# Routing stage and expert start-up: order of the place copies, and where the second expert's weights are loaded

### Which function is being tuned?

```python
order = jnp.argsort(e_flat)                  # (token, choice) pairs by expert
slot_tok = ...                               # block slots -> tokens
xb = x_pad[slot_tok].reshape(n_blocks, MOE_BLOCK, D)
def expert_block(args):
    e, x_blk = args
    hidden = jax.nn.silu(x_blk @ exp_w_gate[e]) * (x_blk @ exp_w_up[e])
    return hidden @ exp_w_down[e]            # 1024 -> 512 -> 1024
yb = lax.map(expert_block, (block_expert, xb))
y = yb.reshape(n_slots, D) * slot_gate[:, None]
out = jnp.zeros((T + 1, D)).at[slot_tok].add(y)[:T]
return rmsnorm(x + out, ln_f_g)
```

### What was edited?

A 16 KB per partition block (`late`) now holds routing's normalized rows, gains and transposed rows, and its four parts are reused: once they are dead, the second expert's gate weights are loaded into it. Another block (`early`, later the two result tiles) takes the first half of the second expert's up weights during routing. Of the first expert's down weights the second half is loaded after the first gather. At the start of `experts` SyncE then asks for the third and fourth experts' weights in an order written out by hand, and its loop starts at the second pass. In GpSimd's loop the places are copied ahead of the names and the gather, and no longer behind them. `d_lo` and `d_hi` swap their addresses; eviction waits also for the split of the up weights in `early`, and the first down split for that of the gate weights in `late`. Declarations and slices that only follow from this are left out.

```diff
         with ExitStack() as c:
             tiles = expert_tiles(k, c, cat, raw, high, lower)
-            with ExitStack() as c2:
-                tables = mix_and_route(k, c2, c, cat, in_parts, tiles, wo, router, gf, retire)
-            experts(k, c, tables, tiles, in_parts, gf, gf_in, x1, ya, yb)
+            with ExitStack() as c1:
+                late = sb("late", [P, KF, D], F32, c1)
+                c2 = c1.enter_context(ExitStack())
+                tables = mix_and_route(k, c2, late, cat, in_parts, tiles, wo, router, gf, retire)
+            experts(k, c, late, tables, tiles, in_parts, gf, gf_in, x1, ya, yb)
 
 
...
     scattered, more_in = ([sem(f"e_{n}{j}") for j in range(2)] for n in ("scattered", "more"))
     nothing = sb("nothing", [1, 4], F32, c)
-    return w, parts, x_g, who, lists, who_made, gathered, (w_d, d_in, scattered, more_in, nothing)
+    early = sb("early", [P, 2, D], F32, c)
+    place = early[:].rearrange("p a n -> p (a n)").rearrange("p (k n) -> p k n", n=FF)
+    block_e = sb("block_e", [P, LISTS], I32, c)
+    block_row = sb("block_row", [P, LISTS], I32, c)
+    halves = sb("halves", [P, 2], I32, c)
+    second = ((block_e, block_row, halves), [sem(f"e_second_gate_in{m}") for m in range(2)], place, sem("e_second_up_in"))
+    return w, parts, x_g, who, lists, who_made, gathered, (w_d, d_in, scattered, more_in, nothing, early, second)
 
 
...
 
 
-def mix_and_route(k, c, out_c, cat, cat_parts, tiles, wo, router, carry, retire):
+def mix_and_route(k, c, late, cat, cat_parts, tiles, wo, router, carry, retire):
 
 
...
         k[n] for n in ("nc", "sb", "sem", "ps", "a", "ident", "ones", "V", "A", "G"))
     MB = LISTS
-    block_e = sb("block_e", [P, MB], I32, out_c)
-    block_row = sb("block_row", [P, MB], I32, out_c)
-    halves = sb("halves", [P, 2], I32, out_c)
-    weights, parts, x, who, lists, who_made, gathered, (w_d, d_in, scattered, more_in, nothing) = tiles
+    weights, parts, x, who, lists, who_made, gathered, (w_d, d_in, scattered, more_in, nothing, early, second) = tiles
+    block_tables, second_gate_in, second_up, second_up_in = second
+    block_e, block_row, halves = block_tables
+    second_gate = [late[:, 2 * m:2 * m + 2].rearrange("p a n -> p (a n)").rearrange("p (k n) -> p k n", n=FF) for m in range(2)]
     (w_g, wg_dram, g_in), (w_u, wu_dram, u_in) = weights["g"], weights["u"]
     (g_hi, g_lo, ghi, glo), (u_hi, u_lo, uhi, ulo) = parts["g"], parts["u"]
...
     cat_hi, cat_lo = cat_parts
     sq = sb("sq", [P, D], mybir.dt.bfloat16, c)
-    h2 = sb("h2", [P, 2, D], F32, c)
-    g2 = sb("g2", [P, D], F32, c)
-    x1T = sb("x1T", [P, KD, P], F32, c)
+    spaces = late[:]
+    h2, g2 = [spaces[:, 0], spaces[:, 3]], spaces[:, 1]
+    x1T = spaces[:, 2].rearrange("p (k n) -> p k n", n=P)
     wr, rb, g2c, router_in = router
     logits = sb("logits", [P, NT, LOGITS], F32, c)
...
     last = len(batches) - 1
     NB = max(t1 - t0 for t0, t1 in batches)
-    blank = h2[:].rearrange("p a n -> p (a n)")[:, 0:SLOT_ROWS * 4 // P]
+    blank = spaces[:, 2:4].rearrange("p a n -> p (a n)")[:, 0:SLOT_ROWS * 4 // P]
     rows = carry[:, 0:NT * 8].rearrange("p (t c n) -> p t c n", t=NT, c=2)
     slot = carry[:, NT * 8:NT * 10].bitcast(U32).rearrange("p (c t) -> p c t", c=2)
...
                 sp.dma_start(pieces(k["x1_dram"][t * P:(t + 1) * P, :]), x1(t)).then_inc(x1_out, 16)
                 sp.wait_ge(h2_done, t + 1)
-                sp.dma_start(k["h2_dram"][t * P:(t + 1) * P, :], h2[:, t % 2]).then_inc(h2_out[t % 2], 16)
+                sp.dma_start(k["h2_dram"][t * P:(t + 1) * P, :], h2[t % 2]).then_inc(h2_out[t % 2], 16)
+                if t == NT - 2:
+                    sp.dma_start(second_up, wu_dram[1].rearrange("(p k) n -> p k n", p=P)[:, 0:4]).then_inc(second_up_in, 16)
             sp.wait_ge(x1_out, 16 * NT)
             sp.wait_ge(turned, 2 * NT)
             sp.wait_ge(ss_done, NT)
+            part = slice(0, KF // 2)
+            sp.dma_start(w_d[0][:, part], a["exp_w_down"][0][0].rearrange("(p k) n -> p k n", p=P)[:, part])\
+              .then_inc(d_in[0][0], 16)
+            sp.wait_ge(part_done, NT)
             for m in range(2):
-                part = slice(KF // 2 * m, KF // 2 * (m + 1))
-                sp.dma_start(w_d[0][:, part], a["exp_w_down"][0][0].rearrange("(p k) n -> p k n", p=P)[:, part])\
-                  .then_inc(d_in[0][m], 16)
-            for j in range(2):
-                sp.wait_ge(h2_out[j], 16 * NT // 2)
+                sp.wait_ge(h2_out[m], 16 * NT // 2)
+                sp.dma_start(second_gate[m], wg_dram[1].rearrange("(p k) n -> p k n", p=P)[:, 4 * m:4 * m + 4])\
+                  .then_inc(second_gate_in[m], 16)
 
         @block.gpsimd
...
 
 
-def experts(k, c, tables, tiles, x_parts, gf, gf_in, x1, ya, yb):
+def experts(k, c, late, tables, tiles, x_parts, gf, gf_in, x1, ya, yb):
 
 
...
     nc, sb, sem, ps, ident, G = (k[n] for n in ("nc", "sb", "sem", "ps", "ident", "G"))
     block_e, block_row, halves, rows, slot, third, late_tiles, listed, lists_in = tables
-    weights, parts, x_g, who, lists, who_made, gathered, (w_d, d_in, scattered, more_in, nothing) = tiles
+    weights, parts, x_g, who, lists, who_made, gathered, (w_d, d_in, scattered, more_in, nothing, early, second) = tiles
+    _, second_gate_in, second_up, second_up_in = second
+    second_gate = [late[:, 2 * m:2 * m + 2].rearrange("p a n -> p (a n)").rearrange("p (k n) -> p k n", n=FF) for m in range(2)]
     (w_g, wg, g_in), (w_u, wu, u_in) = weights["g"], weights["u"]
     wd = k["a"]["exp_w_down"][0]
     HF = KF // 2
-    d_hi, d_lo = (sb(n, [P, KF, D], F32R, c) for n in ("d_hi", "d_lo"))
+    d_lo, d_hi = (sb(n, [P, KF, D], F32R, c) for n in ("d_lo", "d_hi"))
     hT_hi, hT_lo = (sb(n, [P, KF, CAP], F32R, c) for n in ("hT_hi", "hT_lo"))
     (g_hi, g_lo, ghi, glo), (u_hi, u_lo, uhi, ulo) = parts["g"], parts["u"]
...
     x_hi, x_lo = ([part[:, j, :, 0:CAP] for j in range(2)] for part in x_parts)
     hid = sb("hid", [P, FF], F32, c)
-    y = [sb(f"y{j}", [P, D], F32, c) for j in range(2)]
+    y = [early[:, j] for j in range(2)]
     sp_passed, pe_passed = sem("e_sp_passed"), sem("e_pe_passed")
     x1_in, ya_in, yb_in = ([sem(f"c_{n}_in{t}") for t in range(NT)] for n in ("x1", "ya", "yb"))
...
 
             sp.wait_ge(gathered[0], 16)
+            down(0, 0, 1)
             for m in range(2):
                 sp.wait_ge(glo, m + 1)
-                load(sp, w_g, wg, 1, g_in, m)
+                load(sp, w_g, wg, 2, g_in, m)
+            down(1, 1, 0)
+            sp.wait_ge(ulo, 2)
+            load(sp, w_u, wu, 1, u_in, 1)
+            down(1, 1, 1)
+            load(sp, w_u, wu, 2, u_in, 0)
             for m in range(2):
-                sp.wait_ge(ulo, m + 1)
-                load(sp, w_u, wu, 1, u_in, m)
+                sp.wait_ge(dlo, m + 1)
+                down(0, 2, m)
+            sp.wait_ge(ulo, 4)
+            load(sp, w_u, wu, 2, u_in, 1)
             for m in range(2):
-                down(1, 1, m)
+                sp.wait_ge(glo, m + 5)
+                load(sp, w_g, wg, 3, g_in, m)
+            for m in range(2):
+                sp.wait_ge(dlo, m + 3)
+                down(1, 3, m)
+            for m in range(2):
+                sp.wait_ge(ulo, m + 5)
+                load(sp, w_u, wu, 3, u_in, m)
             n_less = sp.value_load(halves[0:1, 1:2], min_val=EXPERTS // 2 - 1, max_val=MAX_HALVES - 1)
-            with sp.Fori(0, n_less) as i:
+            with sp.Fori(1, n_less) as i:
                 for j in range(2):
                     b = 2 * i + j
...
                 for j in range(2):
                     b = 2 * i + j
+                    pool.wait_ge(scattered[j], 16 * i + 16)
+                    pool.sem_inc(passed, 1)
+                    name_places(j, b)
                     pool.wait_ge(gathered[1 - j], 16 * i + 16 + 16 * j)
                     pool.wait_ge(more_in[j], 16 * i + 16)
...
                     pool.sem_inc(passed, 1)
                     gather(1 - j)
-                    pool.wait_ge(scattered[j], 16 * i + 16)
-                    pool.sem_inc(passed, 1)
-                    name_places(j, b)
                     pool.wait_ge(where_made, 2 * b + 2)
                     pool.wait_ge(y_done, b + 3)
...
         @block.scalar
         def _(act):
-            def g_split(b, m, first=False):
-                act.wait_ge(g_in[m], 16 * b + 16)
-                if not first:
-                    act.wait_ge(g_used, 2 * b + m - 1)
+            def g_split(b, m):
+                act.wait_ge(g_in[m], 16 * b)
+                act.wait_ge(g_used, 2 * b + m - 1)
                 act.activation(g_hi[:, 4 * m:4 * m + 4], w_g[:, 4 * m:4 * m + 4], ACT.Copy).then_inc(ghi, 1)
 
-            def u_split(b, m, first=False):
-                act.wait_ge(u_in[m], 16 * b + 16)
-                if not first:
-                    act.wait_ge(u_used, 2 * b + m - 1)
+            def second_gate_hi(m):
```

(53 more changed lines are left out.)

### Where does the old version spend its time?

The page is one execution under the profiler, slowest core; times in us unless marked ns, Lnnn a source line. Parts: engine busy times, 40 slices in busy tenths (PEclk is TensorE's granted clock), DMA queues, the critical chain, the costliest instruction groups (busy, mean ns, idle before and its releaser), DMA issues.

```text
span 1229.3 us, 18223 instructions
## 1 busy us (share of the span) xinstructions
PE 1170.6 (95%) x6582; PEld 881.7 (72%) x6582; DVE 909.1 (74%) x905; ACT 744.4 (61%) x777; POOL 317.7 (26%) x276
## 2 busy tenths in 40 slices
PE   4999999999999999999798999999999999999994
PEld 3777777776788888788565777777777777777761
DVE  4366666656476578556697989898989989898966
ACT  6265656555452336323466777877787787778744
POOL 1000000000211110103145454445444534543420
PEclk9999999999899999999888999999999999999999
DMA  5210100000311031743499999999999999999978
GB/s 188 70 35 18 35 18 20 18 18 1 75 35 35 1 104 35 268 146 104 152 359 390 374 390 380 384 379 390 383 381 385 384 381 381 388 387 385 380 261 317
DMA packets 83202, 271.59 MB, mean 221 GB/s; under 512 B 15680, under 2 KB 45408, under 8 KB 58576
## 3 DMA queue, kind: packets, MB, share of 16 engines
q1 hardware_dynamic: 72656, 247.82, 54.2%
q0 software_dynamic: 9344, 18.89, 4.7%
q10 hardware_dynamic: 1152, 4.19, 0.8%
HBM read 253.47 MB, written 25.79 MB: 227 GB/s over the span
## 4 chain that ended last, share of the span: by engine, by line
PE 51%; DMA 4%; issue 2%; DVE 2%; POOL 1%; ACT 0%; POOLq 0%; SPq 0%; DVEq 0%
PE ps L2437 27%; PE ps L2464 14%; PE ps L2000 5%; PE ps L2420 2%; DMA x_g<-h_dram,who 2%; PE ps L2429 1%; DMA slots<-h 1%; PE ps L1948 1%; DMA w_high<-y_dram 1%; DMA slots<-gf 1%; PE ps L1928 0%; DMA lists<-slots 0%; POOL who L1428 0%; DMA y_dram<-y,where 0%; PE ps L1923 0%
## 5 line engine op out<-in xcount | busy, mean ns | idle before, releaser
L2437 PE MATMUL ps<-w_high,in_hi 128*96 128x512 f32 x512 | 204.5, 399 | 0.5 <-DVE in_lo L2323 0.5
L2437 PE MATMUL ps<-w_lower,in_hi 128*96 128x512 f32 x512 | 202.4, 395 | 0.0
L2437 PE MATMUL ps<-w_high,in_lo 128*96 128x512 f32 x512 | 202.1, 395 | 0.0
L1437 POOL DMA_INDIRECT x_g<-h_dram,who x32 | 162.0, 5063 | 41.1 <-POOL who L1428 28.3
L2347 DVE TENSOR_TENSOR d_lo<-cat,d_hi 128x2048 fp32r<-128x2048 f32 x64 | 146.3, 2287 | 28.6 <-ACT d_hi L2241 28.6
L2309 DVE TENSOR_TENSOR w_lower<-w_raw,w_high 128x2048 fp32r<-128x2048 f32 x64 | 146.3, 2286 | 23.1 <-ACT w_high L2212 22.4
L2314 DVE TENSOR_TENSOR w_lower<-w_raw,w_high 128x2048 fp32r<-128x2048 f32 x64 | 143.4, 2279 | 0.0
L2218 ACT ACTIVATE w_high<-w_raw 128x2048 fp32r<-128x2048 f32 x62 | 118.8, 1918 | 23.8 <-PE ps L2437 23.4
L2241 ACT ACTIVATE d_hi<-cat 128x2048 fp32r<-128x2048 f32 x64 | 122.2, 1911 | 3.0 <-PE ps L2464 2.7
L2212 ACT ACTIVATE w_high<-w_raw 128x2048 fp32r<-128x2048 f32 x62 | 118.4, 1909 | 5.9 <-DMA w_raw<-exp_w_gate 3.9
L519 DVE TENSOR_TENSOR_SCAN prod<-cat,own 128x256 f32<-128x256 f32 (+7 forms) x64 | 83.4, 1345 | 37.0 <-ACT cat L446 36.9
(11 more groups left out here) (348 smaller groups left out, 2355.0 us busy)
## 6 DMA issues: line engine op xcount, KB each, us to landing
w_raw<-exp_w_gate SPq DMA_DIRECT2D x64, 1024.0 KB, 8.1
w_raw<-exp_w_up SPq DMA_DIRECT2D x64, 1024.0 KB, 9.6
cat<-exp_w_down SPq DMA_DIRECT2D x64, 1024.0 KB, 8.8
w_raw<-w_in SPq DMA_DIRECT2D x21, 512.0 KB, 3.9
xt<-x SPq DMA_DIRECT2D x8, 512.0 KB, 6.6
w_raw<-w_out SPq DMA_DIRECT2D x8, 512.0 KB, 6.9
x_g<-x SPq DMA_DIRECT2D x8, 512.0 KB, 4.4
x_dram<-cat SPq DMA_DIRECT2D x8, 512.0 KB, 5.4
```

Source lines behind the costliest of these rows:

```text
L1437: pool.indirect_dma_start(x_g[0:CAP, j, :], None, k["h2_dram"][:, :], bass.IndirectOffsetOnAxis(ap=names, axis=0), bounds_check=T - 1, oob ...
L2437: mm = pe.matmul(out, x_[:, n // 3, :], w_[:, n // 3, :], start=(n == 0), stop=(n == 3 * KD - 1))
```

### How fast was the old version?

| | |
|---|---|
| median of 3 runs | 1230.89 us (1230.01 to 1230.93) |
| span of the profiled execution | 1229.3 us |
| TensorE matmuls busy | 1170.6 us, 95% |
| VectorE busy | 909.1 us, 74% |
| ScalarE busy | 744.4 us, 61% |
| GpSimd busy | 317.7 us, 26% |
| moved by transfers | 271.59 MB, mean 221 GB/s |

### What was expected?

TensorE has no idle time that matters inside the expert loop, so only start-up could change: about 3 us of the 7.8 us hole and perhaps 0.4 us of slow clock, 1230.9 - 3.4 = 1227.5 us, range 1222.7 to 1235.0.

### What happened to the run time?

The kernel now needs 0.68% more time.

| | before | after |
|---|---|---|
| median | 1230.8 us (1230.01 to 1230.93, 4 runs) | 1239.73 us (1239.05 to 1240.58, 4 runs) |
| span of the profiled execution | 1229.3 us | 1238.8 us |
| TensorE matmuls busy | 1170.6 us | 1172.5 us |
| VectorE busy | 909.1 us | 909.0 us |
| moved by transfers | 271.59 MB | 271.59 MB |

The ratio is 1.0068, with a 95% interval of 1.0056 to 1.008: slower by 8.9 us, where 3.4 us less were forecast, and outside the range. The work is the same; the difference is waiting.

The account below looks back on a forecast made before the run.

Parts of the forecast that it names:

- one hole in TensorE's work: Expert start-up, TensorE from 653.91 us: 6.36 us lost around two groups of transposes plus 1.42 us in nine slower matmuls, 7.8 us.
- the late hidden rows: TensorE waits 4.70 us, until 658.61 us, for the second block's hidden rows, because the places are copied only after the gather.
- the late gathered rows: TensorE then also meets the gathered rows of the block with index 3, which land at 659.80 us.
- copying the places first: In GpSimd's loop: lets eviction and the second half of the down weights go sooner, hidden rows at about 654.3 us.
- the gather end on GpSimd at 652.3 us "as before": Start-up gather on GpSimd: its chain of slot writes and list load is untouched, so its end was left at 652.3 us.
- the transfer behind it: Gather's transfer after GpSimd: about 4.5 instead of 7.5 us with 3 MB of weights already loaded, landing near 656.8 us.
- the strongest way to a slower kernel: GpSimd needs VectorE's pause, filled with some 7.5 us of splits: gather ends near 659.8 us, lands near 664.3 us, kernel 1235.4 us.
- All ways to a slower kernel together: Whole kernel: the forecast's chance of slower, 0.23, beside 0.50 for faster and 0.27 for within 0.2%.
- Nothing was counted for the early loads: Routing stage: added loads run while the transfers have room, so no gain or cost was counted for them.

### Why was the prediction wrong?

**The main cause.** The changed kernel took 1239.7 us instead of 1230.8 us, mainly because a gather was held on GpSimd for longer. The gather of the fourth block's rows needs about 1 us on GpSimd, but it didn't end there while VectorE ran its weight splits (the subtractions that make the rest of each weight) one after another. In the kernel before, the place copies stood behind this gather, and ScalarE's eviction (which copies a block's result out of the memory that matmuls write to) and the second half of the split of the down weights waited for them; so VectorE fell idle for 4.24 us, and the gather ended 0.9 us into that pause. With the places copied first, eviction came 7.5 us sooner, VectorE had no pause for 14.5 us, and the gather was held on GpSimd for 14.88 instead of 7.92 us. TensorE's wait for its rows grew from 0.31 to 12.68 us; that more than ate the 4.3 us won on the second block's hidden rows (the product of gate and up, which the down product takes in). From there on the kernel ran 7.6 us late.

**What shows it.** Moving the places alone, with none of the early loads, made the kernel before slower, by the ratio 1.0051 (1.0036 to 1.0066), with the same 14.88 us of the gather on GpSimd. The changed kernel with the places put back, all early loads kept, had the ratio 1.0004 (0.9993 to 1.0015). With the changed kernel's VectorE held until the gather had ended, at a point where it cost 0.42 us, the gather ended 0.9 us after the split before, and the kernel took 1234.7 us, ratio 1.0022 instead of 1.0068. With VectorE held at an earlier point, for 1.69 us, the gather took 1.02 us. In the changed kernel TensorE and ScalarE were idle for the last 4 us in which the gather was held, and behind it another gather took 1.00 us with the DMA engines 0.94 busy; so the work of the other two engines isn't what held it, nor are busy transfers alone.

The Trainium skill's page "SBUF — State Buffer", section "Who interferes with whom", says that a VectorE instruction with two SBUF inputs contends with a GpSimd instruction that reads SBUF. Its section "Summary: rules for kernel authors" says that the second of the two to issue is blocked until the first has finished. The splits have two SBUF inputs, and the direction agrees with the trace; but the gather waited here through six splits of 2.28 us, not for one, so the measured hold is longer than that rule gives. That this contention is what held it was not tried by itself: the runs show that VectorE's splits hold GpSimd, and not by which path.

**The steps of the prediction.**

- The prediction looked for the gain in one hole in TensorE's work at the start of the experts, worth 7.8 us, and named two causes: the late hidden rows and the late gathered rows. Both are in the trace.
- It said that copying the places first takes the first of these waits away. That held: the hidden rows were forecast for 654.3 us, and TensorE went on with them at 654.56 us, after 0.38 instead of 4.70 us of waiting.
- The step that failed was to let the gather end on GpSimd at 652.3 us "as before". The 7.92 us that it had taken there were counted as a cost of the gather, though its end 0.9 us after the start of VectorE's pause marked them as a wait, and though the same change filled that pause. It ended at 659.80 us.
- A second step failed too: the transfer behind it was forecast at 4.5 us, since 3 MB of weights were loaded already. It took 667.92 - 659.80 = 8.1 us, no less than the 7.5 us of before. With VectorE held for 1.69 us, when the gather ended on GpSimd at 646.05 us, the rows landed 5.1 us after its start, so about 4.1 us after that end. The same early loads went with 8.1 and with 4.1 us.
- The prediction did name this mechanism, as the strongest way to a slower kernel: if GpSimd needs VectorE's pause and the change fills it, the gather ends on GpSimd near 659.8 us. It did, at 659.80 us. The time given for that case, 1235.4 us, came out low, mostly by the 3.6 us of the transfer. All ways to a slower kernel together were given a chance of 0.23, and the range ended just below that time, at 1235.0 us.
- Nothing was counted for the early loads. With them and the places behind the gather the ratio was 1.0004, so they neither helped nor cost anything that shows.

**What stays open.** What decides which gap between two splits lets GpSimd in: in the changed kernel two gaps of 0.5 us, under instructions that read one operand from PSUM, the memory that matmuls write to, passed without effect, while with a wait of 0.37 us put in ahead, a gap of the same size sufficed, and the gather took 3.13 us. With the places put back, the one profiled execution had the place copies held for 7.23 us on average; how often that happens isn't known. Two of ten executions with the places moved alone took 1233 to 1234 us, and eight 1238 to 1241 us. Of the 9.5 us between the profiled spans, 1.6 us come from the last down product at a lower granted clock (0.62 against 1.00); the changed kernel with one semaphore more, just as slow at 1240.8 us, did not have it.

### What carries over to other kernels?

When an instruction's duration varies and its end always falls at the same distance behind an event on another engine (here 0.9 us behind one of VectorE's splits, in all seven profiled executions in which the gather was held), read it as a wait and not as a cost, and ask whether the change removes that event. Opening one of two waits that end close together gives at most the distance to the second, and here the first wait was what kept the second short. A stall on a busy engine can be what feeds another one: with GpSimd in a start-up chain, half a microsecond of VectorE's time left free at the right point was worth some 5 us, though the hold then tends to move to GpSimd's next instructions.

### What the hardware did that was not expected

- A gather of about 1 us, and even a copy of 96 single words (0.2 us elsewhere), can stay on GpSimd for 8 to 15 us while VectorE splits without a pause. The held gather ended 0.9 us behind a split, two held copies 0.04 us.
- A semaphore raised by GpSimd's next instruction, a bare increment, had let VectorE go on 0.05 us before the gather's record begins; the same count raised by a memset behind the gather let VectorE go on 0.1 us after the gather's end (655.74 us). Only the second made VectorE wait for the gather's work on GpSimd.
- After pauses of nearly the same length (1.50 and 1.47 us) ahead of the last down product TensorE was granted 0.62 of its clock in the first part of the product in one execution and 1.00 in another, 7.33 against 5.76 us for the same 24 matmuls.
